# Squaring a pair later, the ones in a transfer of their own, and the low half of a tile between the operations of the next, in the leading groups of a four-layer network

### What does this kernel compute?

```python
def rms_norm(x, g):
    xf = x.astype(jnp.float32)
    y = xf * lax.rsqrt(jnp.mean(xf * xf, axis=-1, keepdims=True) + NORM_EPS)
    return (y * g.astype(jnp.float32)).astype(x.dtype)

for layer in range(DEPTH):                      # DEPTH = 2
    h = rms_norm(x, mix_pre_g[layer])
    m = mixer(h)                                # mixer_ab or mixer_cd, by layer
    x = x + rms_norm(m, mix_post_g[layer])
    h = rms_norm(x, ffn_pre_g[layer])
    f = channel_mixer(h, ffn_up[layer], ffn_conv_w[layer], ffn_conv_b[layer], ffn_down[layer])
    x = x + rms_norm(f, ffn_post_g[layer])
# then two hybrid layers: x = x + mix(rms_norm_2(x, norm_g) @ w_in) @ w_out, and a last rms_norm_2
```

### Which lines change?

It has four parts. In a leading group ScalarE squares tiles 2p-2 and 2p-1 behind the halves of tiles 2p and 2p+1, and the last two at the end. The table of constants, one transfer of 1536.5 KB before, comes in two: the identity and the ones (its first 384 columns) go behind the second quarter of x, the rest where the whole stood, and TensorE's first sum of squares waits for the first part alone. In the products and the short product that end a part, ScalarE takes the square of the last tile ahead of the last weight unit's high half, not behind it. And where VectorE makes the new x, the low half of tile k-1 goes between the two operations for tile k, not behind them.

```diff
--- before.py
+++ after.py
@@ -516,7 +516,7 @@
 
                 if tiles[0] == 0:
                     step_no(c, "event")
-                    pe.wait_ge(sem("tables"), 16)
+                    pe.wait_ge(sem("ones"), 16)
                 for k in tiles:
                     pe.wait_ge(sem("sq_done"), 16 * c["event"] - 15 + k)
                     last = mm(BANK[7][:, 0:T], ones, TM[:, k % 4, :], start=k == 0, stop=k == KT - 1)
@@ -899,7 +899,9 @@
                        .then_inc(sem(f"x_in{quarter}"), 16)
                     if quarter == 0:
                         act.dma_start(V[:, 0:KT], vec[:, 0:KT]).then_inc(sem("gains"), 16)
-                act.dma_start(TB[:, :], tab).then_inc(sem("tables"), 16)
+                    if quarter == 1:
+                        act.dma_start(TB[:, :TO["chunk"]], tab[:, :TO["chunk"]]).then_inc(sem("ones"), 16)
+                act.dma_start(TB[:, TO["chunk"]:], tab[:, TO["chunk"]:]).then_inc(sem("tables"), 16)
                 act.dma_start(V[:, KT:], vec[:, KT:]).then_inc(sem("vectors"), 16)
                 c["lead"], c["scale"] = ("mix_pre", 0), True
 
@@ -928,11 +930,13 @@
                             if k == 0:
                                 act.wait_ge(sem("gains"), 16)
                         halve(k, name, l)
-                    for k in (2 * p, 2 * p + 1):
+                    for k in (2 * p - 2, 2 * p - 1) if p else ():
                         square(k, X[:, k, :], "sq_read", e)
                     if p >= 2:
                         high(u0 + SPLIT + p - 2, 0, 0)
                         tick(c)
+                for k in (KT - 2, KT - 1):
+                    square(k, X[:, k, :], "sq_read", e)
                 high(u0 + SPLIT + 6, 0, 0)
                 tick(c)
                 if u0 == 0:
@@ -964,7 +968,8 @@
                 def step(i, j):
                     bank = BANK[(o0 + j) % BANKS]
                     taps_led = led and r.kind == "ffn" and isinstance(i, int) and (i, j) == (1, 0)
-                    early = upo if r.kind in ("m", "add") or taps_led else upo - 1
+                    ends = r.tail and isinstance(i, int) and i * BANKS + j == r.n - 1
+                    early = upo if r.kind in ("m", "add") and not ends or taps_led else upo - 1
                     for h in range(early):
                         high(u0 + SPLIT + j * upo + h, i, per)
                         tick(c)
@@ -1038,10 +1043,12 @@
                         short_wait(act, c, r, u0, m)
                     elif not r.ends_unit(m):
                         step_no(c, "short_out")
+                    if early and m == r.n - 1:
+                        leave(m, BANK[(o0 + m) % BANKS])
                     if m == r.last(m) and r.ends_unit(m):
                         high(u0 + SPLIT + ((m + 1) * r.blocks // UB - 1), 0, 0)
                         tick(c)
-                    if early:
+                    if early and m < r.n - 1:
                         leave(m, BANK[(o0 + m) % BANKS])
 
             def post_norm(name, l, pre, pl):
@@ -1342,11 +1349,12 @@
                         low(at, 0, 0)
                     for k in (2 * p, 2 * p + 1):
                         if post:
-                            then(STT(TM[:, 8 + k % 2, :], M[:, k, :], vcol(post[0], KT * post[1] + k), TM[:, 10, :],
-                                     ALU.mult, ALU.mult))
-                            TT(X[:, k, :], X[:, k, :], TM[:, 8 + k % 2, :], ALU.add).then_inc(sem("x_new"), 1)
+                            STT(TM[:, 8 + k % 2, :], M[:, k, :], vcol(post[0], KT * post[1] + k), TM[:, 10, :],
+                                ALU.mult, ALU.mult).then_inc(sem("dve_step"), 1)
                             if k:
                                 halve(k - 1, pre, pl)
+                            dve.wait_ge(sem("dve_step"), step_no(c, "dve_step"))
+                            TT(X[:, k, :], X[:, k, :], TM[:, 8 + k % 2, :], ALU.add).then_inc(sem("x_new"), 1)
                         else:
                             halve(k, pre, pl)
                     if p == 2 and c.get("owed"):
```

### Where does the old version spend its time?

One profiled execution on the slowest core, in us unless ns is written; L12 is line 12 of the kernel. 1 busy time (PEld: TensorE's weight loads), 2 busy tenths in 40 slices (PEclk: granted clock), 3 DMA queues, 4 the chain that ended last, 5 costly groups with the idle time before them and its releaser, 6 DMA issues.

```text
span 2883.4 us, 54264 instructions
## 1 busy us (share of the span) xinstructions
PE 2792.3 (97%) x20454; PEld 2616.2 (91%) x20454; DVE 1899.2 (66%) x2829; ACT 1378.7 (48%) x1931; POOL 375.1 (13%) x344
## 2 busy tenths in 40 slices
PE   8999999999999999989999999999999999999998
PEld 8998889999988899889999988899878889987887
DVE  4585567666655687668666655586667766676775
ACT  4434555444543457445444443453345454334553
POOL 0060022222211000021222211000000010000001
PEclk9999999999999999999999999999999999999999
DMA  6455445555555454344555555444444455444454
GB/s 227 162 168 183 139 139 176 187 178 186 179 189 187 141 176 154 132 147 147 187 178 186 179 188 188 154 161 162 159 146 156 161 188 164 163 158 149 151 168 139
DMA packets 131916, 481.75 MB, mean 167 GB/s; under 512 B 14768, under 2 KB 14896, under 8 KB 131632
## 3 DMA queue, kind: packets, MB, share of 16 engines
q1 hardware_dynamic: 130608, 475.06, 50.0%
q10 hardware_dynamic: 1152, 4.47, 0.4%
HBM read 477.38 MB, written 2.10 MB: 166 GB/s over the span
## 4 chain that ended last, share of the span: by engine, by line
PE 89%; DVE 5%; ACT 3%; POOL 2%; issue 1%; DMA 1%; ACTq 0%; DVEq 0%; POOLq 0%
PE BANK L450 52%; PE BANK L455 16%; PE BANK L456 8%; PE BANK L471 7%; DVE WLO L1293 2%; ACT WHI L879 1%; PE BANK L522 1%; PE BANK L827 1%; PE BANK L817 1%; PE BANK L462 1%; DMA TB<-tab 1%; PE BANK L676 1%; DVE TM L1885 0%; POOL M L2000 0%; DVE TM L1315 0%
## 5 line engine op out<-in xcount | busy, mean ns | idle before, releaser
L450 PE MATMUL BANK<-H,WHI 128*128 128x256 f32 x8256 | 1518.5, 286 | 33.1 <-DVE H L1303 29.6
L1293 DVE TENSOR_TENSOR WLO<-RING,WHI 128x1024 fp32r<-128x1024 f32 x902 | 1115.4, 1239 | 629.7 <-ACT WHI L879 623.1
L879 ACT ACTIVATE WHI<-RING 128x1024 fp32r<-128x1024 f32 x902 | 950.4, 1055 | 937.6 <-PE BANK L450 415.7
L450 PEld LDWEIGHTS BANK<-H,WHI 128*128 128x128 f32 x8256 | 1300.8, 193 | 43.3 <-issue 35.4
L450 PE MATMUL BANK<-H,WLO 128*128 128x256 f32 x4128 | 1173.3, 284 | 0.0
L450 PEld LDWEIGHTS BANK<-H,WLO 128*128 128x128 f32 x4128 | 797.7, 193 | 0.0
L455 PE MATMUL BANK<-BIGR,WHI 128*128 128x512 f32 x1536 | 543.0, 399 | 3.6 <-DVE BIGR L1913 3.6
L456 PE MATMUL BANK<-BIGR,WLO 128*128 128x256 f32 x1536 | 431.4, 281 | 0.0
L455 PEld LDWEIGHTS BANK<-BIGR,WHI 128*128 128x128 f32 x1536 | 288.6, 188 | 75.8 <-DVE BIGR L1913 4.2
L456 PEld LDWEIGHTS BANK<-BIGR,WLO 128*128 128x128 f32 x1536 | 290.2, 189 | 0.0
L471 PE MATMUL BANK<-WHI,H 128*128 128x512 f32 x640 | 213.7, 403 | 1.7 <-DVE BIG L1391 1.7
(11 more groups left out here) (279 smaller groups left out, 2272.3 us busy)
## 6 DMA issues: line engine op xcount, KB each, us to landing
RING<-w SPq DMA_DIRECT2D x902, 512.0 KB, 3.3
X<-xT ACTq DMA_DIRECT2D x4, 512.0 KB, 10.0
TB<-tab ACTq DMA_DIRECT2D x1, 1536.5 KB, 16.5
outT<-M SPq DMA_DIRECT2D x3, 512.0 KB, 2.9
V<-vec ACTq DMA_DIRECT2D x1, 644.0 KB, 18.7
outT<-M SPq DMA_DIRECT2D x2, 256.0 KB, 3.2
BIG<-pos ACTq DMA_DIRECT2D x1, 128.0 KB, 3.5
V<-vec ACTq DMA_DIRECT2D x1, 8.0 KB, 6.8
```

Of the source, the lines that this page charges most:

```text
L450: last = mm(bank[:, 0:T], wt[s][:, kk, :], x, start=start and n == 0, stop=stop and n == 2)
L879: A(WHI[at % SPLIT][:, :, :], RING[at % RAW][:, :].rearrange("p (k n) -> p k n", k=UB), ACT.Copy)\
L1293: TT(WLO[at % SPLIT][:, :, :], RING[at % RAW][:, :].rearrange("p (k n) -> p k n", k=UB), WHI[at % SPLIT][:, :, :].bitcast(f32), ALU.subtra ...
```

### How fast was the old version?

| | |
|---|---|
| median of 3 runs | 2883.1 us (2882.58 to 2884.81) |
| profiled execution | 2885.24 us, span 2883.4 us |
| PE busy | 2792.3 us (97%) |
| PE weight load busy | 2616.2 us (91%) |
| VectorE busy | 1899.2 us (66%) |
| ScalarE busy | 1378.7 us (48%) |
| GpSimd busy | 375.1 us (13%) |
| share of PE in the chain that ended last | 89% |
| DMA | 167 GB/s mean |

### What happened to the run time?

The kernel needs nearly the same time, 0.24% less.

The changed kernel takes 2876.9 us (median of 11 runs, 2875.49 to 2878.6), the kernel before on the same chip 2883.96 us (2882.27 to 2886.01). The ratio is 0.9976, with a 95% interval from 0.9967 to 0.9985: 7.06 us less, 0.24%. The profiled execution took 2877.71 us, its span is 2875.9 us, where that of before was 2883.4.

What follows compares the result with a forecast made beforehand. TensorE, busy for 97% of the span, was taken to bound the kernel, so only its pauses and slow stretches count. Terms 4.6 + 1.9 + 0.8 = 7.3 us saved gave 2875.8 us, range 2872.8 to 2879.2.

Steps and rivals of the forecast that it cites:

- The pause and what lies behind it: Kernel start: ones in a small early transfer remove 2.8 us of TensorE pause and about 1.8 us of slow matmuls, 4.6 us.
- The ends of the parts: Last tile squared ahead of the weight's high half: about 0.55 us at three ends, 0.2 at the short product, 1.9 us.
- The groups' starts: Four leading groups behind those ends: first low half made ahead of the next tile, 0.2 us each, 0.8 us.
- Squaring a pair later: Inside leading groups: gives slack where TensorE does not wait, and no time.
- The feared other side: Four groups: longer VectorE rounds starve TensorE, some 4 us lost in each, giving 2892 us; chance of slower 0.03.

### Why the prediction came out right, and which of its terms were off

The main cause is the pause at the start. TensorE needed a matrix of ones for its first sum of squares, the ones came with a 1536.5 KB table that landed at 20.3 us, and TensorE stood still from 17.4 us on. With the ones in a 192 KB transfer of their own, and nothing else changed, the kernel took 2878.93 us beside 2883.85, 4.9 us of the 7.06 us that the whole change gave; with everything but that, the medians differ by 2.1 us, with an interval that also holds no difference at all.

- The pause and what lies behind it were forecast at 4.6 us: 2.8 of pause and 1.8 of slow matmuls. In the traces the second sums of squares come 4.85 us earlier. Of that, 2.86 us are the pause (the matmuls ahead of it were done at 17.42 us, the sums started at 20.28). Another 1.58 us lie between the first and the second sums, where the granted clock was 0.67 before and is 1.00 now. That these slow matmuls are a price of standing still was shown by filling the pause with 22 matmuls that nobody reads: the wait still ended at 20.37 us, and the stretch behind it ran at 1.00 and was 1.49 us shorter. The Trainium skill says it in its page "TensorE: Matmul & The Clock Gate", section "What's actually happening": "the default state is throttled, and activity releases the throttle". The traces agree: a 128x256 matmul follows the last one by 0.21 us behind the pause and by 0.12 us later, which are the clock's two levels, 1.2 and 2.4 GHz.

- The other 0.41 us of the 4.85 are luck of this pair. The 48 matmuls ahead of the first sums, which the change doesn't touch, took 8.13 us before and 7.74 in the changed kernel, and 7.17 to 8.13 in all the traces, since the slow matmuls at the very start lasted longer in one execution than in another. Where the sums wait for the whole table, they start at 20.28 to 20.37 us all the same, and the pause takes such a difference up. So the term itself varies: 4.44 us in this pair, while with only the table put back whole the pause was 3.5 us, and 6.64 us lay between the first and the second sums, not 3.74.

- The ends of the parts, forecast at 1.9 us in all, gave 0.92: 0.49, 0.22 and 0.21 us where the last tile's square was put ahead of a weight unit's high half, and nothing at the short product. All five traces of kernels with the square in its new place agree to 0.01 us on the time from the sum of fifteen squares to the last one's (0.83, 1.45, 0.54 and 1.45 us), and so do the three of kernels with the old place (1.32, 1.67, 0.54 and 1.67 us). This is the term that was mis-sized. The 0.55 us was read at one end, behind the first mixer, and carried to all but the short product. Behind that mixer VectorE adds the last tile in 0.42 us; behind the feed-forward parts it reduces two halves of a bank in 0.69 us, so that of ScalarE's high half only 0.43 us were left when the tile was ready, where 0.70 us were left at the first end. Before, behind the first feed-forward part:

```profile
968.11 0.69 DVE L1298 TENSOR_REDUCE M<-BANK 128x256 f32<-128x512 f32 x1 [0.45 <-PE BANK L456]
968.17 1.06 ACT L879 ACTIVATE WHI<-RING 128x1024 fp32r<-128x1024 f32 x1 [1.77 <-PE BANK L456]
969.13 0.40 ACT L997 ACTIVATE TM<-M 128x256 f32<-128x256 f32 x1
```

  The tile is ready at 968.80 us, and the square starts 0.33 us behind it. In the changed kernel's timeline it starts 0.09 us behind the reduce's end at 962.29:

```profile
961.60 0.69 DVE L1305 TENSOR_REDUCE M<-BANK 128x256 f32<-128x512 f32 x1 [0.45 <-PE BANK L456]
962.38 0.42 ACT L1002 ACTIVATE TM<-M 128x256 f32<-128x256 f32 x1 [2.49 <-DVE M L1305]
```

  At the short product, forecast at 0.2 us, GpSimd's sum of the other fifteen squares comes last, and an earlier square only waits for it. This is the changed kernel; before, the same wait was 1.96 us:

```profile
1282.79 0.70 PE L528 MATMUL BANK<-TM,TB 128*128 128x256 f32 x2 [1.97 <-POOL TM L1995]
...
1283.33 0.99 PE L530 MATMUL BANK<-TM,TB 128*128 128x256 f32 x2
```

- The groups' starts, forecast at 0.8 us from taking the first low half ahead of the next tile's new x, gave 0.19, 0.20, 0.07 and 0.18 us, 0.64 in all. The 0.07, behind the short product, can't be told from none: there the gap was 5.93, 5.87 and 6.06 us in three kernels with the old order, and 5.86 us in the changed one.

- Squaring a pair later was forecast to give no time, and gave none that can be told: with the squares put back alone the kernel took 2878.13 us, ratio 0.9983 [0.9973, 0.9992], beside 0.9976 [0.9967, 0.9985] for the whole change, and TensorE's waits for a tile were the same five. The forecast also had it that the tiles are ready behind the lost pause because the squares no longer hold ScalarE up. That reason wasn't needed: with the ones apart and the squares in their old place TensorE waited for no tile there either.

- The feared other side did not come. VectorE's round for a tile did grow from 1.25 to 1.40 us, because the low half now waits for ScalarE ahead of the next tile's new x, but TensorE takes 2.56 us for a tile's 12 matmuls at the lower clock and over 1.4 us at the full one, and it waited for a tile once for each group, at its start, in every trace.

The terms as the traces give them are 4.44 + 0.92 + 0.64 = 6.0 us, where 7.3 was forecast; the medians say 7.06 with some 2.6 us to either side, and can't tell the one from the other. The span of the profiled pair fell by 7.5 us. In it, besides the 0.41 us at the start, the four later groups took 1.2 us less from their first matmuls to their first sums (30.78 us, before 31.98), which no part of the change explains, since these stretches ranged from 30.6 to 33.8 us for one and the same kernel. Other differences of about 1 us each, in the hybrid layers, nearly cancel: in the first of them, for example, the granted clock was 0.50 from 2276.7 to 2280.0 us in the changed kernel, and 1.00 where the same matmuls stand before. The forecast time, 2875.8 us, lies 1.1 us from the median. So the sum came closer than its terms, and that is luck: the term of the ends was twice too large, and in the profiled pair the lengths of slow stretches filled the gap.

### What carries over to other kernels?

If an engine's first use of a small constant waits for a large table, give the constant a transfer of its own, ahead of what is needed later: 192 KB ahead of the rest gave back a pause of 2.9 us and 1.6 us of slow matmuls behind it. Price a pause of TensorE with the slow stretch behind it, and measure that stretch by filling the pause with matmuls that nobody reads. Before one place's saving is multiplied by the number of places, read each place: here the tile's last operation took 0.42 us at one end and 0.69 us at two, and another engine came last at the fourth.

### What did the runs show of the hardware that was not expected?

At the start of the four later groups, each behind a pause of some 5 us, the stretch at the lower clock lasted anything from about 3.0 to 6.2 us (an estimate, from the group's first matmul to the rise that the granted clocks of the windows give), and in one and the same kernel the first group behind a mixer showed both ends of that (48 matmuls from first to first sums took 8.52 us in one execution and 7.15 in another, on another chip). Over four groups that is 3 us, 0.1% of this kernel's time, so one profiled pair can't settle changes of that size; only the parts of it that lie outside such stretches can be set against each other.

The granted clock of the records reads 1.00 from 9.2 to 14.3 us, at the very start, although the matmuls there follow each other by 0.21 us like those at a granted clock of 0.50 later. There the spacing of the matmuls tells the level, not the column.
